# A conditioned convolution step: the old states are loaded and turned during the second dense group instead of under the modulation columns

## The chip, the cores and the metric

The kernel runs on one core of one Trainium2 chip, as one program. The metric is the time of an execution on the device in microseconds. Before the change it is 2838.53 us, the median of three runs (2838.07 to 2838.8).

## The reference

One layer works on 256 prompt rows and 8 x 4 sample rows of 2048 channels. A projection of `c` shifts and scales the rows, a wide matrix makes seven parts of 2048 columns, a width-31 convolution and a width-3 one follow, then output products, LayerNorms and an expert stage that gathers rows of two tables. The sample sequences begin with old states: the last 30 and the last 2 rows of each.

```
mod = silu(c) @ w_mod + b_mod
u = x * (1 + sc1) + sh1
z = u @ w_in                                  # 7 parts of 2048 columns
glu = a_val * sigmoid(a_gate)
ya, new_a = causal_dwconv(buf_a, glu, conv_a_w)      # width 31, buf_a: old state A
yb, new_b = causal_dwconv(buf_b, c_gate * h, conv_b_w)  # width 3, buf_b: old state B
m = (sigmoid(gate_a) * A + sigmoid(gate_b) * B) @ w_o
x = LN1(ALPHA * x + (1 + g1) * m)
x = LN2(ALPHA * x + (1 + g2) * PEER(x * (1 + sc2) + sh2))
```

## The kernel before

Everything lies with channels on the partitions and the 288 rows side by side, so inputs that come by rows are turned first on TensorE (PE), through PSUM, and copied out by VectorE (DVE). PSUM (`ps`) has eight banks.

The program of each engine is written out in order, and semaphores join them. There is no planner; what stands in an engine's text is its order.

- **The modulation columns.** `w_mod` has 24 column blocks of 512; the first eight (`FIRST`), those of `sh1` and `sc1`, are needed before anything else. Each is eight pieces of 512 KB, which GpSimd (POOL) asks for in a ring of seven slots (`modRing`); a slot is free when PE has used its pair (`mod_pair`). For column j and pair p, `mod_pair_of(j, p)` adds into bank 4 + j % 2, and `mod_fold(j)` sums four partial results there. Between the pairs PE turns the small parameters (j = 0) and x (j = 1, 2) in banks 0 to 3, begins group 0 of the dense part there (`early`), and turns the old states in banks 6 and 7 at the places of `STATES_AT`.
- **Dense groups.** `w_in` is used in 28 groups c of 512 columns, each of eight units u. A unit's piece of 512 KB (`raw`, a ring of four) is asked for by SP, split by ScalarE (ACT) into a high part `wH` and by DVE into a low part `wL` (`lo_ready`), and used by 24 matmuls on PE (`weight_unit`, counted in `mm_unit`). Group c adds into banks 4 * (c % 2) and the next three. `psum_free` counts groups that were taken out; group 0 is taken out by ACT (a sigmoid), after its own weight copies for pieces (1,0) to (1,2) and a scaling of xT.
- **The states.** `load_states` on SP asks for 240 rows of state A and 16 of state B, 8 KB each. A round of `turn_states(g)` is twelve turns: for each of four channel blocks, two of state A with 120 rows and one of state B with 16. `take_states(g)` on DVE copies the round into `cyT` in two copies. DVE reads it there at `begin_group`, in group 2 of each of four rounds of seven groups; the first reading is at c = 2, u = 1.

In what follows "(1,5)" is unit 5 of group 1.

Of the kernel before, what the change touches and what calls it, by code (L numbers as in the profile page):

```python
# [29 lines left out]
HA, HB = WA - 1, WB - 1  # L30
# [4 lines left out]
GC = 4  # L35
NG = NCH // GC
UNITS = 8
RING = 4
# [6 lines left out]
NM = 32  # L45
NQ = 7
COLS_FIRST = [NG * which + k for k in range(NG) for which in (1, 0)]
STATES_AT = [(4, 1), (4, 3), (5, 2), (6, 2)]
REST_AT = {c: r for r, c in enumerate([2, 3, 4, 5] + [NQ * g + q for g in range(1, NG) for q in range(4)])}

A_GATE, A_VAL, C_GATE, H_IN, B_GATE, GATE_A, GATE_B = 1, 0, 3, 4, 2, 5, 6
# [64 lines left out]
def hybrid_step(nc, x_prompt, x_sample, state_a, state_b, c_prompt, c_sample, w_mod, b_mod, w_in,  # L116
# [3 lines left out]
    with ExitStack() as ctx:  # L120
# [29 lines left out]
        ident = at("ident", M0 + 29952, [P, P])  # L150
# [75 lines left out]
        ps = ctx.enter_context(nc.psum_tensor("ps", [P, 8, 512], F32))  # L226
# [6 lines left out]
        loaded_state = sem("loaded_state")  # L233
# [109 lines left out]
        def _(sp):  # L343
# [17 lines left out]
            def in_group(g, q):  # L361
                c = NQ * g + q
                col = ORDER[q] * D + g * 512
                for u in range(UNITS):

                    at_least_apart(sp, lo_ready, UNITS * c + u - RING + 1)
                    sp.dma_start(raw[:, u % RING], w_in_v[:, 2 * u:2 * u + 2, bass.ds(col, 512)])\
                      .then_inc(raw_in[u % RING], 16)
                    if isinstance(g, int) and c == 0 and u == RING - 1:
                        load_states()  # L370

            for q in range(NQ):
# [159 lines left out]
        def _(pe):  # L532
# [28 lines left out]
                                             (xsRaw[:, cols(g, n)], SEQ)])  # L561

            def turn_states(g):
                if g == 0:
                    pe.wait_ge(loaded_state, 32)
                pe.wait_ge(turned_out, 8 + g)
                for n in range(GC):
                    for src, at_ in [(stARaw[:, 0, cols(g, n)], 0), (stARaw[:, 1, cols(g, n)], 4 * HA),
                                     (stBRaw[:, cols(g, n)], 8 * HA)]:
                        k = src.shape[0]  # L570
                        at_ += 256 * (n % 2)
                        last = nc.tensor.transpose(ps[:, 6 + n // 2, at_:at_ + k], src, ident[0:k, 0:k])
                last.then_inc(turned, 1)

            def mod_pair_of(j, p):
# [75 lines left out]
            def in_group(c):  # L651

                at_least(pe, psum_free, c - 1)

                if c - 2 in REST_AT:
                    pe.wait_ge(mod_copied, FIRST + REST_AT[c - 2] + 1)
                if c - 3 in REST_AT:
                    pe.wait_ge(mod_out, FIRST + REST_AT[c - 3] + 1)
                for u in range(UNITS):
                    weight_unit(c, c % 2, u)  # L660
                    if c in REST_AT and u % 4 == 0:
                        rest_units(c, u // 2)
                        rest_units(c, u // 2 + 1)
                    if c - 1 in REST_AT and u == 5:
                        rest_fold(c)
# [9 lines left out]
            for j in range(FIRST):  # L675
                for p in range(UNITS // 2):
                    mod_pair_of(j, p)
                    if j == 0:
                        turn_par(p)
                    if j in (1, 2) and p in (0, 2):  # L680
                        turn_x(2 * (j - 1) + p // 2)
                    if j > 0 and p == 1:
                        mod_fold(j - 1)
                    if 3 <= j < 7:
                        early((j - 3) // 2, [4 * ((j - 3) % 2) + p])
                    if j == 7:
                        early(2, [2 * p, 2 * p + 1])
                    if (j, p) in STATES_AT:
                        turn_states(STATES_AT.index((j, p)))
            mod_fold(FIRST - 1)  # L690
            early(3, range(2 * GC))
            pe.wait_ge(mod_out, FIRST)
            pe.wait_ge(turned_out, 12)
            for c in range(1, NIN):
                in_group(c)

# [524 lines left out]
        def _(dve):  # L1221
# [36 lines left out]
            cyA = cyT[:, :, :].rearrange("p (g n) t -> p g (n t)", g=NG)  # L1258

            def take_states(g):  # L1260
                side_ = ps[:, 6:8, :].rearrange("p b (h t) -> p (b h) t", h=2)
                copy_round(8 + g, [
                    (cyA[:, g, 0:GC * 8 * HA].rearrange("p (n t) -> p n t", n=GC), side_[:, :, 0:8 * HA]),
                    (cyA[:, g, GC * 8 * HA:GC * 8 * (HA + HB)].rearrange("p (n t) -> p n t", n=GC),
                     side_[:, :, 8 * HA:8 * (HA + HB)])])

            def take_x(g):
                copy_round(4 + g, [(xT[:, GC * g:GC * g + GC, :], ps[:, 0:4, 0:N])])
# [72 lines left out]
            pre_mod(2)  # L1341
            pre_mod(3)
            early_modulate(1)
            take_states(0)
            split_low_part(0, 1, ybT)
            take_states(1)
            pre_mod(4)
            take_states(2)
            weights(0, 4)
            weights(0, 5)  # L1350
            pre_mod(5)
            early_modulate(2)
            take_states(3)
            split_low_part(0, 2, ybT)
            pre_mod(6)
            weights(0, 6)
# [94 lines left out]
            def in_groups(g, first=False, last=False):  # L1451
                tap = 0
                for q in range(NQ):
                    c = NQ * g + q
                    for u in range(UNITS):
# [5 lines left out]
                            weights(c, u)  # L1461
                        if c == 1 and u == 0:
                            dve.wait_ge(const_ready, 5)
                        if (q, u) in late_units and not first:
                            n = late_units.index((q, u))
                            conv_tap(OWN + n)
                            if n == LATE - 1:
                                taps_done()
# [450 lines left out]
```

## Time and profile before

| | us |
|---|---|
| median of three runs | 2838.53 |
| the profiled execution | 2833.33 |
| its span, first to last instruction | 2831.4 |
| PE busy | 2383.7 (84%) |
| DVE busy | 1742.4 (62%) |
| ACT busy | 654.6 (23%) |
| mean granted PE clock | 0.982 |

The profile is of one execution, whose time is below that of the timed runs; durations are read from it, and differences are put on the median. Times in the rows count from the span's start. PE's matmuls overlap, so a row's busy time may run into the next row's start. "L572" is line 572 of the kernel; PEq, SPq and so on are an engine's instruction queue, and a DMA is booked on the queue that asks for it.

### The profile page before, as it was taken

Reading aid. Unit: us, or ns where it says so; the run is one execution under the profiler, and the core shown is the slowest. Engines: PE = TensorE matmul, PEld = TensorE weight load, DVE = VectorE, ACT = ScalarE, POOL = GpSimd, SP = SyncE. Lnnn points to the kernel's source line nnn. Section 1 sums busy time; section 2 is a strip of 40 time slices with the busy share of each in tenths; the row PEclk is TensorE's granted clock in tenths of the full one; section 3 lists DMA queues with packets and bytes.
Section 4 is the critical chain, followed back from the end, with each engine's and each line's share of the span. In section 5 each row is a group of like instructions: output and inputs, shape, how many; then the busy total and the mean of one; then the engine's idle time right before and its main releaser. Section 6 shows DMA issues by size and latency. Waiting matters only on the chain.

```text
span 2831.4 us, 36954 instructions
## 1 busy us (share of the span) xinstructions
PE 2383.7 (84%) x13736; PEld 1675.7 (59%) x13736; DVE 1742.4 (62%) x3163; ACT 654.6 (23%) x911; POOL 854.2 (30%) x804
## 2 busy tenths in 40 slices
PE   6899999999999999989797777777777777777775
PEld 2499999999999999979742322222222322222222
DVE  2258768768789554547755555555675755555545
ACT  1142333333333453436420111111101101111011
POOL 3212110110110000000454445454344545455442
PEclk9899999999999999999999999999999999999998
DMA  9977775785774655545899999999999999999996
GB/s 305 329 260 268 241 274 197 235 285 185 245 254 138 198 179 178 176 128 185 337 422 422 422 422 421 421 422 422 422 422 418 393 422 422 422 422 422 422 422 285
DMA packets 210206, 910.30 MB, mean 321 GB/s; under 512 B 18918, under 2 KB 18918, under 8 KB 134950
## 3 DMA queue, kind: packets, MB, share of 16 engines
q0 software_dynamic: 112448, 713.35, 62.2%
q1 hardware_dynamic: 97611, 194.98, 21.4%
q8 instruction: 95, 1.56, 0.2%
q14 instruction: 52, 0.42, 0.0%
HBM read 902.09 MB, written 7.86 MB: 321 GB/s over the span
## 4 chain that ended last, share of the span: by engine, by line
PE 48%; DMA 35%; DVE 9%; issue 5%; POOL 1%; ACT 1%; POOLq 0%; DVEq 0%; SPq 0%; ACTq 0%
DMA vRing<-in_peer_v,idxV 22%; PE ps L610 12%; PE ps L614 12%; PE ps L612 12%; DMA uRow<-in_peer_u,idxU 9%; PE ps L859 7%; DMA modRing<-in_w_mod 2%; PE ps L635 2%; DVE uRow L1770 2%; DVE acc L1402 1%; DVE wL L1325 1%; PE ps L585 1%; DMA raw<-in_w_q 1%; DMA uRow<-in_peer_v,idxV 1%; POOL vRing L482 1%
## 5 line engine op out<-in xcount | busy, mean ns | idle before, releaser
L859 PE MATMUL ps<-vRing,diag 128*128 128x512 f32 x2176 | 1009.3, 608 | 348.5 <-DMA vRing<-in_peer_v,idxV 324.8
L859 PEld LDWEIGHTS ps<-vRing,diag 128*128 128x128 f32 x2176 | 397.3, 192 | 955.8 <-issue 842.7
L610 PE MATMUL ps<-actH,wH 128*128 128x288 f32 x2816 | 846.7, 301 | 21.2 <-DVE actL L1297 18.0
L612 PE MATMUL ps<-actL,wH 128*128 128x288 f32 x2816 | 834.6, 296 | 0.0
L614 PE MATMUL ps<-actH,wL 128*128 128x288 f32 x2816 | 831.8, 295 | 0.0
L1325 DVE TENSOR_TENSOR wL<-raw,wH 128x1024 fp32r<-128x1024 f32 x352 | 428.7, 1223 | 347.4 <-ACT wH L906 345.7
L610 PEld LDWEIGHTS ps<-actH,wH 128*128 128x128 f32 x2816 | 530.8, 188 | 48.0 <-issue 32.7
L906 ACT ACTIVATE wH<-raw 128x1024 fp32r<-128x1024 f32 x352 | 372.4, 1060 | 719.9 <-PE ps L614 637.7
L614 PEld LDWEIGHTS ps<-actH,wL 128*128 128x128 f32 x2816 | 533.3, 189 | 0.0
L612 PEld LDWEIGHTS ps<-actL,wH 128*128 128x128 f32 x2816 | 531.7, 189 | 0.1
L482 POOL DMA_INDIRECT vRing<-in_peer_v,idxV x272 | 326.8, 1202 | 481.5 <-PE ps L859 438.6
L1770 DVE SCALAR_TENSOR_TENSOR uRow<-uRow,u2Last 128x2048 f32<-128x2048 f32 x128 | 292.2, 2291 | 237.7 <-DMA uRow<-in_peer_u,idxU 234.3
L475 POOL DMA_INDIRECT uRow<-in_peer_u,idxU x272 | 332.7, 1223 | 221.5 <-DVE uRow L1770 139.9
L1770 DVE SCALAR_TENSOR_TENSOR uRow<-uRow,u2First 128x2048 f32<-128x2048 f32 x112 | 255.5, 2291 | 211.7 <-DMA uRow<-in_peer_u,idxU 207.8
L1402 DVE SCALAR_TENSOR_TENSOR acc<-gluP,wAg,acc 128x256 f32<-128x256 f32 x480 | 230.2, 480 | 0.0
L435 POOL DMA_DIRECT2D restRing<-in_w_mod x128 | 90.4, 711 | 461.9 <-PE ps L635 451.9
L1190 ACT ACT_TABLE_LOAD x18 | 23.1, 1283 | 860.2 <-DVE uRow L1770 860.1
L1402 DVE SCALAR_TENSOR_TENSOR acc<-gluS,wAg,acc 128x32 f32<-128x32 f32 x480 | 118.4, 247 | 0.0
L1770 DVE SCALAR_TENSOR_TENSOR uRow<-uRow,ps 128x2048 f32<-128x2048 f32 x32 | 72.9, 2286 | 51.0 <-DMA uRow<-in_peer_u,idxU 50.1
L1198 ACT ACTIVATE diag<-ident,wts 128x128 f32<-128x128 f32 x288 | 86.1, 387 | 13.3 <-DVE wts L1759 10.1
L585 PE MATMUL ps<-modRing,siluC 128*32 128x512 f32 x256 | 45.2, 789 | 31.8 <-DMA modRing<-in_w_mod 31.8
L417 POOL DMA_DIRECT2D modRing<-in_w_mod x64 | 45.5, 717 | 83.9 <-PE ps L585 82.8
(231 smaller groups left out, 1087.2 us busy)
## 6 DMA issues: line engine op xcount, KB each, us to landing
raw<-in_w_in SPq DMA_DIRECT2D x224, 512.0 KB, 4.2
restRing<-in_w_mod POOLq DMA_DIRECT2D x128, 512.0 KB, 6.9
modRing<-in_w_mod POOLq DMA_DIRECT2D x64, 512.0 KB, 8.4
raw<-in_w_b_out SPq DMA_DIRECT2D x32, 512.0 KB, 3.7
raw<-in_w_a_out SPq DMA_DIRECT2D x32, 512.0 KB, 4.1
raw<-in_w_o SPq DMA_DIRECT2D x32, 512.0 KB, 3.8
raw<-in_w_q SPq DMA_DIRECT2D x32, 512.0 KB, 4.4
uRow<-in_peer_u,idxU POOLq DMA_INDIRECT x288, 16.3
```

Source lines behind the costliest of these rows:

```text
L435: pool.dma_start(restRing[:, v % MRING], w_mod_v[:, k:k + 2, col:col + 512])\
L475: pool.indirect_dma_start(uRing[k % 4][:, :], None, peer_u, bass.IndirectOffsetOnAxis(ap=idxU[:, par_, k:k + 1], axis=0))\
L482: pool.indirect_dma_start(vRing[:, k % 4, :], None, peer_v, bass.IndirectOffsetOnAxis(ap=idxV[:, par_, k:k + 1], axis=0))\
L610: nc.tensor.matmul(out, wh, actH[:, kc, :], start=(kc == 0), stop=False, skip_group_check=True)
L612: nc.tensor.matmul(out, wh, actL[:, kc, :], start=False, stop=False, skip_group_check=True)
L614: mm = nc.tensor.matmul(out, wl, actH[:, kc, :], start=False, stop=(kc == NCH - 1), skip_group_check=True)
L859: mm = nc.tensor.matmul(ps[:, 4 + n, :], diag[:, k, :], vRing[:, k % 4, n * 512:(n + 1) * 512], start=(first and k == 0), stop=True, skip_ ...
L906: nc.scalar.activation(wH[:, u % RING], raw[:, u % RING], ACT.Copy).then_inc(hi_ready, 1)
L1198: nc.scalar.activation(diag[:, k, :], ident[:, :], ACT.Copy, scale=wts[:, par_, k:k + 1]).then_inc(diag_ready, 1)
L1325: V.tensor_tensor(wL[:, u % RING], raw[:, u % RING], wH[:, u % RING].bitcast(F32), ALU.subtract).then_inc(lo_ready, 1)
L1402: chain.link(V.scalar_tensor_tensor(out=out, in0=src, scalar=w, in1=out, op0=ALU.mult, op1=ALU.add))
L1770: V.scalar_tensor_tensor(out=row, in0=row, scalar=1.0, in1=u2_of(t), op0=ALU.mult, op1=ALU.mult, accum_out=dots[:, par_, k:k + 1]).then_in ...
```

## The change

The two state transfers move on SP's queue from behind the first four weight pieces to behind the first piece of group 1. The four rounds of turns leave the modulation columns; two stand in group 1 before unit 2, two before unit 5, in banks 0 to 3, which group 0 has left, at columns 0 or 256. DVE copies two rounds after its piece (1,5) and two after piece (2,0). Group 2, which uses banks 0 to 3 again, waits for the last copy. The wait of SP for the x turns stays.

```diff
-STATES_AT = [(4, 1), (4, 3), (5, 2), (6, 2)]
...
-                    if isinstance(g, int) and c == 0 and u == RING - 1:
+                    if isinstance(g, int) and c == 1 and u == 0:
                         load_states()
...
             def turn_states(g):
-                if g == 0:
-                    pe.wait_ge(loaded_state, 32)
-                pe.wait_ge(turned_out, 8 + g)
                 for n in range(GC):
...
-                        at_ += 256 * (n % 2)
-                        last = nc.tensor.transpose(ps[:, 6 + n // 2, at_:at_ + k], src, ident[0:k, 0:k])
+                        at_ += 256 * (g % 2)
+                        last = nc.tensor.transpose(ps[:, n, at_:at_ + k], src, ident[0:k, 0:k])
...
+                if c == 2:
+                    pe.wait_ge(turned_out, 12)
                 for u in range(UNITS):
+                    if c == 1 and u == 2:
+                        pe.wait_ge(psum_free, 1)
+                        pe.wait_ge(loaded_state, 32)
+                        turn_states(0)
+                        turn_states(1)
+                    if c == 1 and u == 5:
+                        pe.wait_ge(turned_out, 10)
+                        turn_states(2)
+                        turn_states(3)
                     weight_unit(c, c % 2, u)
...
-                    if (j, p) in STATES_AT:
-                        turn_states(STATES_AT.index((j, p)))
             mod_fold(FIRST - 1)
             early(3, range(2 * GC))
             pe.wait_ge(mod_out, FIRST)
-            pe.wait_ge(turned_out, 12)
...
             def take_states(g):
-                side_ = ps[:, 6:8, :].rearrange("p b (h t) -> p (b h) t", h=2)
+                h = 256 * (g % 2)
+                dve.wait_ge(turned, 8 + (g | 1) + 1)
...
-            take_states(0)
             split_low_part(0, 1, ybT)
-            take_states(1)
             pre_mod(4)
-            take_states(2)
             weights(0, 4)
             weights(0, 5)
             pre_mod(5)
             early_modulate(2)
-            take_states(3)
...
+                        if c == 1 and u == 5:
+                            take_states(0)
+                            take_states(1)
+                        if c == 2 and u == 0:
+                            take_states(2)
+                            take_states(3)
```

On SP, before (`raw` are weight pieces, `stARaw` and `stBRaw` the states):

```order
L353 DMA xsRaw<-in_x_sample 32x2048
L367 DMA raw<-in_w_in 128x2x512 x4
L358 DMA stARaw<-in_state_a 120x2x2048 [waits turned]
L359 DMA stBRaw<-in_state_b 16x2048
L367 DMA raw<-in_w_in 128x2x512 [waits lo_ready] x52
```

and after:

```order
L352 DMA xsRaw<-in_x_sample 32x2048
L366 DMA raw<-in_w_in 128x2x512 x4
L366 DMA raw<-in_w_in 128x2x512 [waits lo_ready] x5
L357 DMA stARaw<-in_state_a 120x2x2048 [waits turned]
L358 DMA stBRaw<-in_state_b 16x2048
L366 DMA raw<-in_w_in 128x2x512 [waits lo_ready] x47
```

Five weight pieces that wait for DVE's subtractions now stand in front of the states.

On PE in group 1, after the change, from the last matmuls of unit (1,1) into the first block of turns (`L606` to `L610` are the dense matmuls):

```order
L606 MATMUL ps<-actH,wH 128x288
L608 MATMUL ps<-actL,wH 128x288
L610 MATMUL ps<-actH,wL 128x288
L568 MATMUL ps<-ident,stARaw 128x120 [waits loaded_state,psum_free]
L568 MATMUL ps<-ident,stARaw 128x120
L568 MATMUL ps<-ident,stBRaw 128x16
L568 MATMUL ps<-ident,stARaw 128x120 x2
L606 MATMUL ps<-actH,wH 128x288 [waits lo_ready]
```

Before, only dense matmuls stand in that place; now 24 turns (of which the middle rows, alike, are not all shown) stand between two units, and 24 more before unit (1,5).

On DVE, before, under the modulation columns (`cyT` takes the states, `modT` a modulation column, `wL` a weight piece):

```order
L1229 COPY cyT<-ps 128x960 [waits turned]
L1229 COPY cyT<-ps 128x64 [waits v_chain]
L1256 TENSOR_TENSOR modT<-modT,ps 128x36 [waits mod_folded]
L1229 COPY cyT<-ps 128x960 [waits turned]
L1229 COPY cyT<-ps 128x64 [waits v_chain]
L1325 TENSOR_TENSOR wL<-raw,wH 128x1024 [waits hi_ready] x2
```

and after, in the same place:

```order
L1302 TENSOR_TENSOR actL<-ybT,actH 128x1152 [waits act_hi]
L1260 TENSOR_TENSOR modT<-modT,ps 128x36 [waits mod_folded]
L1330 TENSOR_TENSOR wL<-raw,wH 128x1024 [waits hi_ready] x2
L1260 TENSOR_TENSOR modT<-modT,ps 128x36 [waits mod_folded]
L1289 TENSOR_SCALAR ybT<-xT,modT 128x256 [waits mod_out]
```

The pair of subtractions for pieces (0,4) and (0,5) no longer stands behind copies of the states.

## Rows read from the trace of the kernel before

**Rows 1.** The page's chain of waits: shares of the span by engine.

```profile
PE 48%; DMA 35%; DVE 9%; issue 5%; POOL 1%; ACT 1%; POOLq 0%; DVEq 0%; SPq 0%; ACTq 0%
```

**Rows 2.** Two stretches: length, busy us of engines, granted clock, DMA share, GB/s.

```profile
core 0: us, PE busy (x) PEld busy (x) DVE busy (x) ACT busy (x) POOL busy (x), PEclk, DMA share, GB/s
60.00:142.00 82.00, 64.67 (x408) 37.17 (x400) 24.44 (x41) 12.64 (x15) 24.97 (x37) 0.85 0.95 321
...
163.00:300.00 137.00, 137.00 (x1421) 134.09 (x1420) 100.34 (x237) 40.88 (x44) 24.65 (x36) 1.00 0.81 281
```

**Rows 3.** What PE waited for up to 145 us: total us, times, longest.

```profile
PE ps L585 <- DMA modRing<-in_w_mod: 31.8, 13, 6.6
```

**Rows 4.** The SP queue: start, us, what is asked for.

```profile
59.77 0.36 SPq L358 DMA_DIRECT2D stARaw<-in_state_a  x1
```

**Rows 5.** DMA issues up to 200 us: KB each, us from issue to landing.

```profile
stARaw<-in_state_a SPq DMA_DIRECT2D x1, 1920.0 KB, 18.5
```

**Rows 6.** The SP queue's transfers from 65 to 70 us: packets, MB, share.

```profile
q1 hardware_dynamic: 113, 0.80, 72.6%
```

**Rows 7.** Stretches of 10 us, columns as in rows 2.

```profile
40.00:50.00 10.00, 10.00 (x44) 4.24 (x40) 2.65 (x3) 0.00 (x0) 2.82 (x4) 1.00 0.77 278
...
70.00:80.00 10.00, 3.47 (x19) 1.60 (x19) 0.19 (x1) 0.00 (x0) 0.92 (x2) 0.65 1.01 245
80.00:90.00 10.00, 7.17 (x34) 3.79 (x33) 0.00 (x0) 0.60 (x1) 4.23 (x6) 0.67 1.03 387
...
100.00:110.00 10.00, 10.00 (x75) 5.83 (x73) 1.68 (x4) 2.49 (x3) 5.24 (x8) 0.99 0.89 308
110.00:120.00 10.00, 10.00 (x76) 6.02 (x68) 4.21 (x6) 0.60 (x1) 5.54 (x8) 1.00 0.98 352
```

**Rows 8.** PE in order of time: start, us, form, count, idle time before and releaser.

```profile
77.77 1.93 PE L585 MATMUL ps<-modRing,siluC 128*32 128x512 f32 x8 [6.53 <-DMA modRing<-in_w_mod]
...
129.25 1.07 PE L585 MATMUL ps<-modRing,siluC 128*32 128x512 f32 x8 [1.49 <-DMA modRing<-in_w_mod]
...
141.18 0.95 PE L596 MATMUL ps<-sel,modZ 128*128 128x9 f32 x8
```

**Rows 9.** The chain of waits in order of time: start, us, what (x instructions).

```profile
45.34 3.44 PE ps L546 x12
...
52.35 2.23 PE ps L546 x12
...
94.35 3.04 PE ps L572 x12
...
102.70 1.92 PE ps L572 x12
...
848.98 2.32 DVE acc L1402 x8
...
1187.70 1.75 PE ps L736 x16
```

**Rows 10.** ACT at the start of group 1, columns as in rows 8.

```profile
155.62 1.13 ACT L964 ACTIVATE tmp<-ps 128x1152 f32<-128x1152 f32 x1 [0.77 <-PE ps L614]
...
158.88 1.06 ACT L906 ACTIVATE wH<-raw 128x1024 fp32r<-128x1024 f32 x1 [1.18 <-PE ps L614]
162.08 1.06 ACT L906 ACTIVATE wH<-raw 128x1024 fp32r<-128x1024 f32 x1 [2.14 <-PE ps L614]
```

**Rows 11.** DVE under the columns, as in rows 8.

```profile
108.64 0.19 DVE L1256 TENSOR_TENSOR modT<-modT,ps 128x36 f32<-128x36 f32 x1 [2.56 <-PE ps L596]
113.43 1.42 DVE L1229 COPY cyT<-ps 128x960 f32<-128x960 f32 x2 [4.60 <-PE ps L572]
114.76 2.35 DVE L1325 TENSOR_TENSOR wL<-raw,wH 128x1024 fp32r<-128x1024 f32 x2
```

**Rows 12.** A dense stretch with the 16 key turns, columns as in rows 2.

```profile
1150.00:1200.00 50.00, 50.00 (x380) 50.00 (x379) 24.53 (x27) 19.10 (x18) 0.00 (x0) 1.00 0.56 180
```

**Rows 13.** A stretch at a lower granted clock, columns as in rows 2.

```profile
65.00:67.50 2.50, 1.74 (x10) 1.40 (x14) 2.43 (x3) 1.69 (x2) 0.00 (x0) 0.72 1.03 221
67.50:70.00 2.50, 2.50 (x15) 0.90 (x7) 0.64 (x1) 0.00 (x0) 0.49 (x1) 0.60 1.00 227
```

More of the change, by code:

```diff
@@ L1260, in take_states @@
             def take_states(g):
-                side_ = ps[:, 6:8, :].rearrange("p b (h t) -> p (b h) t", h=2)
+                h = 256 * (g % 2)
+                dve.wait_ge(turned, 8 + (g | 1) + 1)
                 copy_round(8 + g, [
-                    (cyA[:, g, 0:GC * 8 * HA].rearrange("p (n t) -> p n t", n=GC), side_[:, :, 0:8 * HA]),
+                    (cyA[:, g, 0:GC * 8 * HA].rearrange("p (n t) -> p n t", n=GC), ps[:, 0:4, h:h + 8 * HA]),
                     (cyA[:, g, GC * 8 * HA:GC * 8 * (HA + HB)].rearrange("p (n t) -> p n t", n=GC),
-                     side_[:, :, 8 * HA:8 * (HA + HB)])])
+                     ps[:, 0:4, h + 8 * HA:h + 8 * (HA + HB)])])
             def take_x(g):
```

## The prediction

> **What bounds the kernel now.** I read the chain of waits first, then the table of stretches, then what ends the idle time of TensorE (PE) and of the SP queue. Over the whole span the chain lies on PE for 48% and on DMA for 35% [rows 1]. Two stretches matter. From 60 to 142 us, the modulation columns, the DMA engines are 0.95 busy and PE 64.67 of 82 us. From 163 to 300 us, in the dense groups, PE is busy 137.00 of 137 us [rows 2]. So the first is paced by DMA with PE close behind, the second by PE alone. Before 145 us PE waits 31.8 us, in 13 waits, for the column ring [rows 3].
>
> The old states enter in the first stretch. SP asks for them at 59.77 us [rows 4], and the big transfer lands 18.5 us later [rows 5]. On the way the SP queue takes 72.6% of the engines' time [rows 6], and the chip moves 245 GB/s from 70 to 80 us against 387 from 80 to 90, at the same busy share of about 1 [rows 7]: the states are a slow transfer as well as an extra one. PE then stands 6.53 us for a column at 77.77 us, and in no later row of the columns does it stand that long [rows 8].
>
> **The change, part by part.** Three things move: two transfers on SP's queue, four rounds of 12 turns on PE, and eight copies on VectorE (DVE). Nothing is dropped, so the sum is what the dense stretch must now carry less what the early stretch gives back.
>
> *What the dense stretch pays.* A round is 1.92 us on the chain at the full clock and 3.04 at the low one [rows 9]. With the step to the next matmul I count 2.0. Four rounds are 8.0 us, now between the units of group 1, where PE has no idle time to take them in. The chain follows PE from there until DVE takes it over at 848.98 us [rows 9], so nothing absorbs them: ScalarE (ACT) and DVE prepare a weight piece when PE has freed its slot, and move back with PE. From below, at the rate of the 16 key turns that took 1.75 us [rows 9], 48 turns are 5.3 us. From above, four rounds at the low clock are 4 x 3.04 = 12.2. I take 8.0, the rate of the same rounds at the full clock, since the dense groups run at it.
>
> *The waits that the change adds.* PE now waits at the third unit of group 1 for group 0's banks and for the states. ACT empties the banks with the 1.13 us sigmoid that starts at 155.62. Its copy for piece (1,5) starts at 162.08, when PE has finished unit (1,1), so PE comes 5.3 us after the banks are free [rows 10]. Cost 0; if the sigmoid were late, PE would stand with all of group 1 behind it, for 1.1 us at most. DVE's copies are 1.42 us a round [rows 11], 2.8 a place, with weight piece (1,6) queued behind them. The rounds end 4.0 us after unit (1,1), the copies at 6.8. That piece needs unit (1,2), which ends at 4.0 + 3.2 = 7.2, a unit being 162.08 - 158.88 = 3.2 us, and then ACT's 1.06 us copy [rows 10]. So they are hidden with 1.5 us left. PE's second stop needs the first copies, done at 6.8, and PE is there at 4.0 + 3 x 3.2 = 13.6. Group 2 needs the last copies three units, 9.6 us, after its second stop. All 0, and at most one set of copies, 2.8 us, if that cover fails.
>
> *What the early stretch gives back.* Two candidates. First, four rounds leave PE: three of them lie on the chain, one of 3.04 and two of 1.92 us [rows 9], 6.9 together; the fourth stood between two column waits. Second, the states no longer slow the columns from 60 to 78 us. But they stay inside the stretch: SP asks for them behind the first weight piece of group 1, which needs the first DVE subtraction of the pair at 114.76. That pair stood behind a state copy at 113.43, and without it only behind the modulation add at 108.64 [rows 11]. Without the states the columns run ahead by the bytes missing meanwhile: 387 - 245 GB/s for some 14 us is 2.0 MB, with the states' own 2.1 MB (256 rows of 8 KB) 4.1 MB, or 10.6 us at 387 GB/s. The ask then comes near 108.64 + 1.2 - 10.6 = 99 us. Some 20 of the 64 column pieces, 27 us of transfer, are still to be used then, and the states go in between with the share they had before. The lead is handed back, in a new long wait of PE between 100 and 120 us. The pair that began column 7 at 129.25, after a wait for DMA, is again set by the same total of bytes. What can be gained is idle time of the engines: shares of 0.89 and 0.98 from 100 to 120 us make 1.1 + 0.2 = 1.3 us [rows 7]. From 129.25 to the end of the last fold at 142.1 us PE runs without a wait [rows 8] and has no turn, so that tail keeps its length. Lower end 0 (bytes alone count), upper end 6.9 + 1.3 = 8.2 (the turns go, the idle time too, and nothing replaces them). I take 1.5, near the idle time, because a DMA wait stands at the start of that tail.
>
> *The clock.* Twelve turns of x took 3.44 us at 45.34 and 2.23 us at 52.35 [rows 9]: the first at 1.2 GHz, the second at 2.4, though PE was busy 10.00 of 10 us from 40 to 50 (the granted clock reads 1.00 there, and I go by the durations) [rows 7]. So a stretch of turns did not bring the clock up. Against that, the 16 key turns inside dense matmuls left the granted clock at 1.00 from 1150 to 1200 us [rows 12]. The new places are longer: two rounds, 4.0 us, twice. A low stretch costs as at 65 to 70 us, where granted clocks of 0.72 and 0.60 make 1.4 + 2.0 = 3.4 us at half rate [rows 13], so 1.7 us lost. I count one such fall; the ends are none and both, 2 x (1.7 + 1.1), the 1.1 being a round at the low clock less one at the full.
>
> The Trainium skill, "TensorE: Matmul & The Clock Gate", section "Part 4: PE-mode transpose", says that transposing does not engage the full clock, since it does not count as PE-busy in the same way; by that rule both places fall. The x turns agree, the key turns do not decide it.
>
> **Sum.** 8.0 - 1.5 + 1.7 = +8.2 us. The profiled execution took 2833.33 us (span 2831.4 and 1.9 around it), so 2841.5 on its scale. The median of the timed runs lies 5.2 us above it: 2838.53 + 8.2 = 2846.7 us is the forecast.
>
> **Rivals.**
> 1. *The clock holds* in both places. The key turns speak for it, the x turns against. 8.0 - 1.5 = +6.5 us, 2845.0.
> 2. *The clock falls in both places*, with a round of each at the low clock: 8.0 - 1.5 + 2 x 2.8 = +12.1 us, 2850.6. The length of the new blocks speaks for it; that no dense stretch of before has such a block leaves it open.
> 3. *Not slower: the early stretch keeps its lead.* The states, asked for later, pass without starving the columns, and both the 6.9 us of chain turns and the 1.3 us of idle engines are gained: 8.0 - 8.2 = -0.2 us, 2838.3. It decides the outcome if the pair of 129.25 us starts before about 123. For it: the rounds at 94.35 and 102.70 are on the chain, so PE was the later one there. Against it: the busy share of the DMA engines was 0.89 and more in those same stretches.
> 4. *The states land late*, and PE stands at the third unit of group 1. Every us after 162 costs one; a landing at 172 would make 2856.7. Against it: an ask at 99 and twice the 18.5 us come to 136.
>
> **How the numbers follow.** Chances: forecast 0.36, rival 1 0.27, rival 2 0.14, rival 3 0.20, rival 4 0.03. A measurement of this kernel can tell about 0.2%, 5.7 us, from no change, so 2832.9 to 2844.2 us counts as the same. Of rival 3, 0.05 falls below that and 0.15 into it; of rival 1, which lies 0.8 us beyond the border, I give 0.17 to "same", and of the forecast 0.02. So faster 0.05, same 0.34, slower 0.61. The range of 2839.5 to 2852 us leaves out the far half of rival 3, rival 4 and the upper end of rival 2; the forecast's own range is 2844.5 to 2849.
>
> **What would show it.** In the profile after: no state transfer near 60 us and no column wait of 6 us at 72 to 78; the states asked for near 95 to 105 us behind nine weight pieces, and a long column wait soon after; column 7 one or two us earlier; 48 turns in two blocks of about 4 us inside group 1 with no wait in front; a granted clock below 1.00 for one stretch between 160 and 185 us. I am wrong if column 7 starts over 5 us earlier, if the states are asked for after the columns are done, or if PE waits at either block.

## The result, and the profile after

The changed kernel takes 2845.11 us (median of 18 runs, 2837.99 to 2847.72), the kernel before 2837.80 us in the same series (18 runs, 2834.32 to 2842.32). The ratio is 1.0024, interval [1.0017, 1.0031]: slower by 6.8 us, 4.8 to 8.8. The forecast was +8.2 us, 1.0029. The profiled execution of the changed kernel took 2845.48 us with a span of 2843.4.

In the page's chain DMA and POOL stand one point higher each and PE where it was, which says little [rows 1]:

```profile
PE 48%; DMA 36%; DVE 9%; issue 5%; POOL 2%; ACT 1%; POOLq 0%; DVEq 0%; SPq 0%; ACTq 0%
```

The two stretches say more. PE is less busy under the columns, 58.31 us where it was 64.67, and as busy as before in the dense groups, but there at a granted clock of 0.99 [rows 2]:

```profile
60.00:142.00 82.00, 58.31 (x352) 32.60 (x352) 18.69 (x36) 13.41 (x16) 24.39 (x37) 0.81 0.93 316
...
163.00:300.00 137.00, 137.00 (x1400) 132.34 (x1399) 99.08 (x229) 39.46 (x41) 21.50 (x31) 0.99 0.74 256
```

SP now asks for the states at 94.59 us instead of 59.77 [rows 4]:

```profile
94.59 0.48 SPq L357 DMA_DIRECT2D stARaw<-in_state_a  x1
```

The large transfer lands 20.6 us after the ask, 18.5 before [rows 5], and the small one, asked for at 95.11, after 23.6:

```profile
stARaw<-in_state_a SPq DMA_DIRECT2D x1, 1920.0 KB, 20.6
stBRaw<-in_state_b SPq DMA_DIRECT2D x1, 128.0 KB, 23.6
```

The idle time of PE for the column ring, 31.8 us in 13 waits before [rows 3], is 39.6 in 15:

```profile
PE ps L581 <- DMA modRing<-in_w_mod: 39.6, 15, 6.6
```

In order of time (start, us, form, count, idle time before it) the wait of 6.53 us at 77.77 [rows 8] is gone, and two others stand later, behind the new place of the load:

```profile
108.31 1.94 PE L581 MATMUL ps<-modRing,siluC 128*32 128x512 f32 x8 [6.28 <-DMA modRing<-in_w_mod]
...
119.25 1.94 PE L581 MATMUL ps<-modRing,siluC 128*32 128x512 f32 x8 [5.56 <-DMA modRing<-in_w_mod]
126.14 1.06 PE L581 MATMUL ps<-modRing,siluC 128*32 128x512 f32 x8
...
143.83 0.61 PE L606 MATMUL ps<-actH,wH 128*128 128x288 f32 x1 [4.81 <-DVE actL L1302]
```

Column 7 begins at 126.14 instead of 129.25. The last row is a mark that I use for every kernel below: the first matmul after the wait of 4.8 us that all of them have in front of the last part of group 0. In the trace of before it is this one, 3.1 us later:

```profile
146.94 0.61 PE L610 MATMUL ps<-actH,wH 128*128 128x288 f32 x1 [4.81 <-DVE actL L1297]
```

The slow transfer has moved along with the load. From 70 to 80 us the chip moves 387 GB/s where it was 245, and 242 and 266 from 100 to 120 where it was 308 and 352 [rows 7]; the last row here is the stretch with the second block of turns in it and what follows at once:

```profile
70.00:80.00 10.00, 6.09 (x38) 3.48 (x34) 0.00 (x0) 0.60 (x1) 3.98 (x6) 0.89 1.03 387
...
100.00:110.00 10.00, 3.72 (x22) 1.19 (x22) 0.00 (x0) 0.00 (x0) 1.41 (x2) 0.75 1.03 242
110.00:120.00 10.00, 4.44 (x22) 3.40 (x22) 3.42 (x8) 1.16 (x1) 1.41 (x2) 0.50 1.01 266
...
170.00:180.00 10.00, 10.00 (x59) 8.41 (x58) 5.03 (x6) 2.12 (x2) 0.00 (x0) 0.84 0.52 157
```

The chain of waits (start, us, what) has the turns as two pieces, and then the first 64 matmuls of L631, my second mark:

```profile
159.37 3.98 PE ps L568 x24
...
173.14 4.17 PE ps L568 x24
...
191.58 1.88 PE ps L631 x64
```

The same mark in the chain of before:

```profile
184.38 1.88 PE ps L635 x64
```

So the time went here. At the first mark the changed kernel is 146.94 - 143.83 = 3.1 us ahead, at the second 191.58 - 184.38 = 7.2 us behind. Between the marks it takes 47.75 us where before takes 37.44, 10.3 more: 3.98 + 4.17 = 8.15 in the two pieces, 10 x (1 - 0.84) = 1.6 at the lower granted clock, and 0.6 besides. Most of the 0.6 is no part of the change. Right behind the wait at mark 1 both kernels run for some us at the lower clock, and in these two executions not equally long: over the first 8 us the granted clock is 0.65 in the changed kernel,

```profile
143.83:151.83 8.00, 8.00 (x41) 8.00 (x42) 3.08 (x3) 6.33 (x4) 0.56 (x1) 0.65 0.72 260
```

and 0.72 in before, which makes 8 x 0.07 = 0.56 us:

```profile
146.94:154.94 8.00, 8.00 (x45) 8.00 (x46) 3.44 (x3) 6.73 (x4) 0.56 (x1) 0.72 0.69 251
```

The 7.2 us at the second mark are the size of the change in the medians, though a mark of one execution is known to a few us only (below). The two profiled spans differ by 12.0 us; the other 4.8 arise after the second mark, and since single executions of either kernel spread over 8 to 10 us, I take nothing from them.

### The profile page after: what moved, and what is told of

Its sections match the earlier page's. It is cut to its first block, busy times and chain, and to the rows that moved or that the text cites. A ratio compares the mean times of both kernels' runs of the same rounds, so it can differ in the third digit from the quotient of the medians.

```text
span 2843.4 us, 36958 instructions
## 1 busy us (share of the span) xinstructions
PE 2386.1 (84%) x13736; PEld 1677.4 (59%) x13736; DVE 1741.9 (61%) x3163; ACT 654.9 (23%) x911; POOL 857.0 (30%) x804
## 4 chain that ended last, share of the span: by engine, by line
PE 48%; DMA 36%; DVE 9%; issue 5%; POOL 2%; ACT 1%; POOLq 0%; DVEq 0%; SPq 0%; ACTq 0%
DMA vRing<-in_peer_v,idxV 23%; PE ps L606 12%; PE ps L610 12%; PE ps L608 11%; DMA uRow<-in_peer_u,idxU 9%; PE ps L863 7%; DMA modRing<-in_w_mod 3%; PE ps L631 2%; DVE uRow L1777 1%; DVE acc L1403 1%; DVE wL L1330 1%; PE ps L581 1%; DMA raw<-in_w_q 1%; DMA uRow<-in_peer_v,idxV 1%; POOL vRing L481 1%
## 5 line engine op out<-in xcount | busy, mean ns | idle before, releaser
L606 PE MATMUL ps<-actH,wH 128*128 128x288 f32 x2816 | 847.8, 301 | 19.1 <-DVE actL L1302 15.3
L610 PE MATMUL ps<-actH,wL 128*128 128x288 f32 x2816 | 832.0, 295 | 0.0
L606 PEld LDWEIGHTS ps<-actH,wH 128*128 128x128 f32 x2816 | 531.7, 189 | 46.7 <-issue 34.0
L610 PEld LDWEIGHTS ps<-actH,wL 128*128 128x128 f32 x2816 | 534.2, 190 | 0.0
L581 PE MATMUL ps<-modRing,siluC 128*32 128x512 f32 x256 | 45.1, 786 | 39.7 <-DMA modRing<-in_w_mod 39.6
```

The costliest lines, as they stand in the source:

```text
L606: nc.tensor.matmul(out, wh, actH[:, kc, :], start=(kc == 0), stop=False, skip_group_check=True)
L610: mm = nc.tensor.matmul(out, wl, actH[:, kc, :], start=False, stop=(kc == NCH - 1), skip_group_check=True)
```

## The experiments

The tables and rows below are from one profiled execution of each kernel, the ratios from its timed runs against runs of the kernel before on the same chip. Times are us; "between" is the second mark less the first, "clock" the granted clock of the first 8 us behind mark 1, and "rest" is "between" less 8 x (1 - clock), so without what the low stretch behind the wait cost in that execution.

```
kernel                              mark 1   mark 2  between  clock  rest   ratio to before, interval
before                              146.94   184.38    37.44   0.72  35.2   1
changed                             143.83   191.58    47.75   0.65  45.0   1.0024 [1.0017, 1.0031]
1 load early, turns late            143.71   189.18    45.47   0.77  43.6   1.0015 [1.0006, 1.0025]
2 changed, 44 of 48 turns out       140.90   179.87    38.97   0.62  35.9   0.9986 [0.9977, 0.9995]
3 changed, rounds spread            145.91   191.64    45.73   0.74  43.7   1.0023 [1.0012, 1.0034]
4 load behind the columns           128.74   174.56    45.82   0.71  43.5   0.9981 [0.9971, 0.9991]
5 before, 33 of 48 turns out        144.39   181.95    37.56   0.70  35.2   0.9996 [0.9987, 1.0005]
6 before, no load                   134.54   172.40    37.86   0.66  35.1   0.9967 [0.9954, 0.9979]
7 as 4, rounds spread               133.01   179.41    46.40   0.65  43.6   0.9972 [0.9961, 0.9983]
8 changed, other rows per transfer  138.47   184.11    45.64   0.74  43.6   1.0013 [1.0003, 1.0024]
9 before, rows packed               140.24   178.23    37.99   0.64  35.1   0.9973 [0.9963, 0.9983]
10 as 7, rows packed                131.99   172.73    40.74   0.74  38.7   0.9947 [0.9934, 0.9960]
```

One caution on this table: the changed kernel and numbers 2 and 3 run the same code up to mark 1, and reach it at 143.83, 140.90 and 145.91; numbers 4 and 7 share theirs as well, and reach it at 128.74 and 133.01. So mark 1 of a single execution is known to some 5 us only. What lies between the marks is steady once the clock behind mark 1 is taken out. The four kernels without turns there have a rest of 35.1 to 35.2, and numbers 1, 3, 4, 7 and 8, with 48 turns there, three for each channel block, 43.5 to 43.7: the turns cost 8.3 to 8.5 us. The changed kernel's 45.0 holds the 1.6 us of the later fall of the clock besides.

**1. Only the turns moved.** The load goes back to its place of before.

```
-                    if isinstance(g, int) and c == 1 and u == 0:
+                    if isinstance(g, int) and c == 0 and u == RING - 1:
                         load_states()
```

> The changed kernel with one part undone: SP asks for the states at the old place, behind the first four weight pieces; the turns stay in group 1. Theory (the total of bytes sets the start of column 7, wherever in the stretch the states pass): the long column waits are back at 70 to 80 us and gone from 100 to 120, column 7 starts at 125 to 129 us, and the time is the changed kernel's within 3 us, +5 to +10 us on before. Rival (asking later is itself what made the columns end 3.1 us sooner): column 7 starts at 129 us or later and the time is 3 us or more above the changed kernel's. Second rival (PE paced the columns): column 7 starts before 123, for the chain turns are gone.

Measured: 2842.46 us against 2839.56. As the theory had it, the long column wait is back near 78 us (7.43 us), none between 100 and 120 is over 2.1, and column 7 begins at 126.02. Mark 1 is where the changed kernel has it (143.71 and 143.83): no difference between the two places of the load in the column stretch can be told, within the scatter of some 5 us. The blocks are 3.98 us each in the chain, and the granted clock does not fall behind them:

```profile
158.43 3.98 PE ps L568 x24
...
172.20 3.98 PE ps L568 x24
```

The stretch that read 0.84 in the changed kernel:

```profile
170.00:180.00 10.00, 10.00 (x70) 8.54 (x69) 5.12 (x6) 1.55 (x3) 0.00 (x0) 1.00 0.48 149
```

Between the marks it is 8.03 us longer than before, 8.4 by the rest; the two blocks are 7.96 of it. The medians of this kernel and the changed one can't be told apart (their intervals overlap).

**2. The turns left out.** Each round of the changed kernel turns only the 16 rows of its last channel block; the other 44 of 48 turns are left out, with all waits and copies kept (both rounds of a place write the same columns).

```
-                for n in range(GC):
-                    for src, at_ in [(stARaw[:, 0, cols(g, n)], 0), (stARaw[:, 1, cols(g, n)], 4 * HA),
-                                     (stBRaw[:, cols(g, n)], 8 * HA)]:
+                for n in range(GC - 1, GC):
+                    for src, at_ in [(stBRaw[:, cols(g, n)], 8 * HA)]:
```

> The changed kernel with 44 of the 48 turns left out: one turn of 16 rows is left in each round, so most of the copied states are not the states. Theory (the turns are paid in full in the dense groups): 4 x (2.0 - 0.2) = 7 us less than the changed kernel, and the low stretch of the clock behind the second block gone, 1 to 2 us more; so -2 to +1 us on before. Rival (part of the turns fits beside the dense matmuls, and what is paid is the stop itself): at most 4 us less than the changed kernel, +3 us or more on before.

Measured: 2832.61 us, 0.14% below before where the changed kernel is 0.24% above: 0.38%, 10.8 us, some 3 either way. The turns cost no less than they last, 44/48 of 8.15 = 7.5 us; the surplus of 3 is not more than the uncertainty. Between the marks only 1.5 us over before are left, half of them the clock behind mark 1. Without the turns the change would gain 4 us (1.4 to 6.5): that is its early give-back, as the timed runs see it.

**3. The rounds spread.** One round each before units 2, 3, 5 and 6 of group 1, instead of two before units 2 and 5; DVE's copies come one unit later.

```
                     if c == 1 and u == 2:
                         ...
                         turn_states(0)
+                    if c == 1 and u == 3:
                         turn_states(1)
                     if c == 1 and u == 5:
                         ...
                         turn_states(2)
+                    if c == 1 and u == 6:
                         turn_states(3)
```

> The changed kernel with one round in front of each of units 2, 3, 5 and 6 of group 1 instead of two and two; the copies follow one piece later. Theory (blocks of 4 us make the clock fall, single rounds don't): granted clock 1.00 all through 155 to 190 us, four rounds of 2.0 us each, and 0.5 to 2 us less than the changed kernel. Rival (the clock falls for other reasons, or each stop has its own cost): the same time or up to 1.5 us more.

Measured: 2845.02 us, the ratio of the changed kernel. In the chain the rounds are four pieces of 1.92 us, of which this is the first, and in the stretch of the third and fourth the granted clock is 1.00, as in the next:

```profile
160.82 1.92 PE ps L568 x12
```

```profile
170.00:180.00 10.00, 10.00 (x73) 9.19 (x71) 3.60 (x4) 2.12 (x2) 0.00 (x0) 1.00 0.53 173
```

So a round costs 1.92 us in this place too, and cutting the blocks in half gains nothing that the timed runs can see. That does not show what the theory says, that blocks of 4 us make the clock fall: number 1 has such blocks and no fall.

**4. The load behind the last column.** SP asks for the states behind the fourth weight piece of group 1 instead of the first; the turns stay as changed.

```
-                    if isinstance(g, int) and c == 1 and u == 0:
+                    if isinstance(g, int) and c == 1 and u == RING - 1:
                         load_states()
```

> The changed kernel with SP asking for the states three weight pieces later, behind piece (1,3), which waits for the last subtraction of group 0. Theory (bytes set the columns' end, and the states take about 10 us of the engines there): no column wait over 3 us after 95 us, the states land at 140 to 155 us, before PE's stop, column 7 starts at 115 to 120 us, and the time is 5 to 9 us below the changed kernel's, between -2 and +2 us on before. Rival (PE is next in line, with 13 us for each column's four pairs): 2 to 3 us at most. Second rival (the states land late, beside the saving of xT, and PE waits at unit 2): no gain, and a wait there in the profile.

Measured: 2832.42 us, faster than both kernels, by 5.4 us than before (2.6 to 8.2) and by 0.43% (12 us) than the changed one: more than the theory's -2 to +2 and 5 to 9. Column 7 begins at 111.05, before the 115 to 120 expected. The ask stands at 118.82 us:

```profile
118.82 0.48 SPq L357 DMA_DIRECT2D stARaw<-in_state_a  x1
```

Mark 1, again with only the usual wait:

```profile
128.74 0.61 PE L606 MATMUL ps<-actH,wH 128*128 128x288 f32 x1 [4.81 <-DVE actL L1302]
```

From there the blocks cost what they cost elsewhere (45.82 between the marks). The large transfer lands 14.6 us after the ask, at 133.4 (expected 140 to 155), and PE comes for the states at 143.8 without a wait. So the changed kernel's loss was avoidable: between the load's two places inside the column stretch no run tells a difference, and behind it PE does not wait for it. Whether it costs something else there isn't shown; no run has the late turns without the load.

**5. Before, with few turns.** Rounds 1 to 3 of the kernel before make one turn of twelve.

```
-                for n in range(GC):
+                for n in range(GC if g == 0 else 1):
                     for src, at_ in [(stARaw[:, 0, cols(g, n)], 0), (stARaw[:, 1, cols(g, n)], 4 * HA),
-                                     (stBRaw[:, cols(g, n)], 8 * HA)]:
+                                     (stBRaw[:, cols(g, n)], 8 * HA)][0 if g == 0 else 2:]:
```

> The kernel before, with 33 of the 48 turns of the states left out (rounds 1 to 3 turn one row of 12 each; the waits, the copies and the load stay, so the rows of state that are not turned are wrong). It asks what the turns themselves cost while they stood between the modulation columns. Theory A (in the first 145 us the DMA engines' bytes set the pace, and TensorE's work between columns lies in idle time): between 0 and 3 us less than the kernel before. Theory B (TensorE's own time between columns counts, and the 3.1 us by which the changed kernel reaches the second dense group earlier are the turns): 5 to 7 us less, as the turns take about 1.6 us a round there plus their waits on the copies. The first L606 matmul at 288 columns tells the same in the profile: 146.9 us in the kernel before; 144 to 147 by A, 140 to 142 by B.

Measured: 2836.16 us against 2837.72; the interval, 3.7 us less to 1.4 more, has no change in it and excludes the 5 to 7 us of theory B. Mark 1 comes 2.55 us earlier, inside the scatter:

```profile
144.39 0.61 PE L610 MATMUL ps<-actH,wH 128*128 128x288 f32 x1 [4.81 <-DVE actL L1297]
```

Under the columns most of PE's turns lay in time that the transfers took anyway: the 33 turns, 33/48 of 8.4 = 5.8 us in a dense group, cost 1.1 us there and 3.7 at most.

**6. Before, without the load.** The two transfers and PE's wait for them are left out; the turns read what lay there.

```
                 sp.wait_ge(turned, 8)
-                sp.dma_start(stARaw[:, :, :], state_a.rearrange("(h q) d -> q h d", h=2)).then_inc(loaded_state, 16)
-                sp.dma_start(stBRaw[:, :], state_b).then_inc(loaded_state, 16)
```

> The kernel before with the two transfers of the states left out (2.05 MB; SP's wait in front of them stays, and the turns read the rows of x that lay there, so the states are wrong). It asks what the transfer costs where it stood in before. The version with the load behind the last column gained about 12 us on the changed kernel. Theory A (all of that is the transfer's share of the DMA engines ahead of the columns): 9 to 13 us less than the kernel before, with the first L606 matmul at 130 to 135 us instead of 146.9. Theory B (only its bytes count, at the 387 GB/s of the stretches beside it: 2.05 MB are 5.3 us): 4 to 6 us less, the first L606 matmul at 140 to 143 us.

Measured: 2826.79 us against 2837.72, 0.33% or 9.4 us less by the ratio, 6.0 to 13.1 by the interval. Mark 1 stands 12.4 us earlier than in before:

```profile
134.54 0.61 PE L606 MATMUL ps<-actH,wH 128*128 128x288 f32 x1 [4.81 <-DVE actL L1293]
```

Theory A, by the mark clearly and by the time just so: the load costs more than 2.05 MB at 387 GB/s, 5.3 us, would.

**7. The late load with spread rounds.** Numbers 3 and 4 together.

> The version with the load behind the last column of the stretch, and its four rounds of turns spread: one round each before units 2, 3, 5 and 6 of the second dense group instead of two before units 2 and 5. Theory A (a round costs TensorE its 2.0 us wherever it stands, and the granted clock does not fall behind a block of two): the same as the version with two blocks within 0.1%, 0.998 of the kernel before. Theory B (a block of 4 us lets the granted clock fall once, 1.7 us): 0.06% less than the version with two blocks, 0.9975 of the kernel before. The granted clock in the 40 us behind the first dense matmul tells the two apart better than the time.

Measured: 2830.30 us, 0.9972 [0.9961, 0.9983], where number 4 had 0.9981 [0.9971, 0.9991]: no difference can be told, and the granted clock is 1.00 from 140 to 180 us in both, so there was no fall to save: theory A. A round, in order of time, is four such trios, and the next channel block starts 0.46 us (148.89 - 148.43) behind:

```profile
148.43 0.37 PE L568 MATMUL ps<-ident,stARaw 120*128 120x120 f32 x2
148.73 0.23 PE L568 MATMUL ps<-ident,stBRaw 16*128 16x16 f32 x1
148.89 0.42 PE L568 MATMUL ps<-ident,stARaw 120*128 120x120 f32 x2
```

**8. Other rows per transfer.** State a's 240 rows are loaded as 128 and 112 partitions, not as twice 120.

```
-                sp.dma_start(stARaw[:, :, :], state_a.rearrange("(h q) d -> q h d", h=2)).then_inc(loaded_state, 16)
+                sp.dma_start(stARaw[:, 0, :], state_a[0:P, :]).then_inc(loaded_state, 16)
+                sp.dma_start(stARaw[0:8 * HA - P, 1, :], state_a[P:8 * HA, :]).then_inc(loaded_state, 16)
```

> The changed kernel with state a's 240 rows loaded as 128 and 112 partitions instead of twice 120 in one transfer: the same bytes and the same turns in number (8 per round of 128 and 112 rows instead of 120 and 120). In the changed kernel the 1.92 MB took 20.6 us to land. Theory A (the 120 partitions leave one of the DMA engines out and the transfer is slow by its shape): it lands in 14 to 18 us, and the kernel is 1 to 4 us less than the changed one, 1.001 to 1.002 of the kernel before. Theory B (it is slow because it shares the engines with columns and weights, whatever its shape): 19 to 22 us, and the time of the changed kernel, 1.002 to 1.003 of the kernel before.

Measured: 2840.95 us against 2837.72. Asked for at 94.56 us, the parts land after 13.6 and 15.0 us, not 20.6:

```profile
stARaw<-in_state_a SPq DMA_DIRECT2D x1, 1024.0 KB, 13.6
stARaw<-in_state_a SPq DMA_DIRECT2D x1, 896.0 KB, 15.0
```

The stretch from 100 to 110 us, in which the load is under way in both kernels, moves 299 GB/s in place of 242, at about the same busy share:

```profile
100.00:110.00 10.00, 5.91 (x28) 4.05 (x28) 2.00 (x7) 0.00 (x0) 2.82 (x4) 0.75 1.02 299
```

The landing speaks for theory A, the transfer was slow by its shape; but its reason, that 120 partitions leave one DMA engine out, isn't shown by any run. The time can't decide: the kernel's gain on the changed one, 0.11% or 3 us, lies in A's range, and the two intervals overlap.

**9. Before, with the rows packed.** The 240 rows of state a and the 16 of state b are 256 rows, two tiles of 128: three transfers (128, 112 and 16 rows) as in number 8, and 8 turns in a round instead of 12.

```
+                sp.dma_start(stARaw[8 * HA - P:P, 1, :], state_b).then_inc(loaded_state, 16)
...
-                    for src, at_ in [(stARaw[:, 0, cols(g, n)], 0), (stARaw[:, 1, cols(g, n)], 4 * HA),
-                                     (stBRaw[:, cols(g, n)], 8 * HA)]:
+                    for src, at_ in [(stARaw[:, 0, cols(g, n)], 0), (stARaw[:, 1, cols(g, n)], P)]:
```

> The kernel before with its load and turns where they were, but the 240 rows of state a and the 16 of state b packed into two tiles of 128 partitions: three transfers (128, 112 and 16 rows) instead of two, and 8 turns in a round instead of 12, with the same bytes. The kernel before without the load was 9.4 us shorter, and without three quarters of its turns 1.1 us (not told from nothing). Theory A (most of the load's cost is its shape: 20.6 us in the changed kernel for twice 120 rows, 13.6 and 15.0 us for 128 and 112 rows): 2 to 5 us less than the kernel before, ratio 0.998 to 0.9995, landing in 11 to 14 us instead of 18.5. Theory B (the cost is the bytes, the shape only changes when they land): within 1.5 us of the kernel before.

Measured: 2830.33 us against 2837.13, 0.27% or 7.7 us less, 4.8 to 10.5: theory B is out, and it is more than theory A's 2 to 5. Mark 1 stands 6.7 us earlier than in before. The two parts of state a land after 9.0 and 14.0 us instead of 18.5. How much of the 7.7 is the transfers and how much the 16 turns fewer isn't separated; by number 5, where 33 turns fewer were worth 1.1 us and 3.7 at most, the turns can be the smaller part of it.

**10. The late load, spread and packed.** Numbers 7 and 9 together.

> The version with the load behind the last column and the turns spread over four units of the second dense group, with the rows packed in the same way: 8 turns in a round instead of 12. Theory A (the turns stand in full on TensorE's path there, 0.166 us each): 16 turns fewer are 2.7 us less than the same version unpacked, ratio 0.996 to 0.9965 of the kernel before (0.9972 unpacked); a round of 8 takes 1.3 to 1.45 us in the chain where one of 12 took 1.92. Theory B (the short turns of 16 rows cost next to nothing and the others set the time): 0 to 1 us less, 0.997; a round takes 1.7 to 1.9 us. Nothing waits for the load there, so its shape should not matter to the time.

Measured: 2821.91 us against 2837.13, 0.9947 [0.9934, 0.9960]: 15 us less than the kernel before and the fastest of all. Theory B is out and theory A's size was missed: 7 us less than number 7 by the ratios, not 2.7, and the 8 turns of a round take 0.87 us in the chain, not 1.3 to 1.45. The turns are 4 x (1.92 - 0.87) = 4.2 us of the 7; the other 3 are not more than the uncertainty.

```profile
150.97 0.87 PE ps L568 x8
...
172.73 1.89 PE ps L631 x64
```

By the rest it takes 3.5 us more than before, and the four rounds are 3.5 of chain, so they are still paid in full, but at less than half.

## Why the prediction was right, step by step

**The dense stretch pays the turns: right in size and place.** Forecast 8.0 us; 8.15 in the changed kernel's chain, 7.96 in number 1's, and 8.3 to 8.5 by the rest of the five kernels with these turns. Number 2 shows it from the other side: without 44 of the turns 0.7 us of the rest over before are left.

**The added waits cost nothing: right.** PE's only wait between 143 and 200 us is the 4.8 us that before has as well. ACT's sigmoid starts at 153.01 us and takes 1.13, so the banks are free at 154.1, and the turns come at 159.4. DVE's copies are issued as forecast, four of a place together, 2.74 us (forecast 2.8), each behind the block of PE that it needs:

```profile
163.39 2.74 DVE L1233 COPY cyT<-ps 128x960 f32<-128x960 f32 x4 [1.61 <-PE ps L568]
...
177.35 2.74 DVE L1233 COPY cyT<-ps 128x960 f32<-128x960 f32 x4 [1.79 <-PE ps L568]
```

**The early stretch gives back little: right in kind, the size rather too small.** Forecast 1.5 us with bounds of 0 and 8.2; the marks show 3.1, with a scatter of some 5 us, and number 2 about 4 (1.4 to 6.5). The reasoning held at each step that can be read: the ask forecast for 99 us came at 94.59, the lead of 10.6 us that the absent load gives is the 9.4 by ratio and 12.4 by mark of number 6, and it was handed back in two waits of 6.28 and 5.56 us at 108 and 119, where I expected one. Column 7 was forecast one or two us earlier and came 3.1 earlier; in numbers 2 and 3, with the same code up to there, it begins at 123.20 and 128.22, so one execution's start of it tests little. Number 5 shows why the 6.9 us of turns that the chain of before showed on PE were not gained: without 33 of these turns the kernel is 1.1 us shorter, not told from nothing. A chain names what was late last, and here a column was right behind it.

**One fall of the clock, 1.7 us: seen in the profile and of that size, but not a property of the change.** The changed kernel shows one fall, 0.84 from 170 to 180 us, 1.6 us. But numbers 1, 4 and 8 have the same two blocks, of 3.98 us each, and their granted clock reads 1.00 in every stretch of 10 us from the first block to well behind the second. So rival 1, the clock that holds, describes three of four profiled executions, and rival 2, a fall in both places, none. The Trainium skill, "TensorE: Matmul & The Clock Gate", section "Part 4: PE-mode transpose", says that transposes do not count as PE-busy in the same way; by that rule both places should have fallen each time. These traces do not agree: of eight blocks one was followed by a fall. What set that one off is open. The x turns, which the prediction counted for the rule, were a weak witness: at the start of the kernel the column pairs ran as slowly as they did, 1.93 us where the pair at 54.51 us takes 1.07, and PE waited between them as well, as here:

```profile
34.43 1.93 PE L585 MATMUL ps<-modRing,siluC 128*32 128x512 f32 x8 [1.61 <-DMA modRing<-in_w_mod]
```

**The sum.** Forecast +8.2, measured +6.8 (4.8 to 8.8). With the sizes now known, about 8.4 for the turns, 3 to 4 back and between 0 and 1.6 for the clock, it comes to 4 to 7. That the total came out so near is in part luck: the early stretch seems to have given back some 2 us more than the 1.5 forecast, and the 1.7 for the clock, which one of the four profiled kernels with such blocks shows, stood against it. The forecast and rival 1 (+6.5) both lie in the measured interval, so the time doesn't tell them apart; the traces of numbers 1, 4 and 8 speak for rival 1. Rivals 2 (+12.1) and 3 (-0.2) are out by the time. Rival 4 is out by the trace: the states have landed at 95.11 + 23.6 = 118.7, and PE comes for them at 159.

**Where the expected gain of such a change lies.** The load was the dear part of the old place, 9.4 us (6.0 to 13.1, number 6), and the turns the cheap one, about 1 (number 5). The change moves the turns to where they are paid in full and leaves the load among the columns. Number 4 moves the load behind the columns, and the balance turns: about -9.4 for the load, -1 to -4 for the turns' old place, +8.4 for the new one, so -2 to -5, measured -5.4 (-8.2 to -2.6).

## What to carry to other kernels

In this kernel PE's work was cheap where PE waits for transfers and paid in full where it never waits; the load was the other way round. When a step consists of a transfer and the work on it, price the two parts in both places, and move each by itself. Before reading a few us off one execution's timeline, compare executions that run the same code up to that point.

## What the runs showed of the hardware that was not expected

The shape of a transfer set its rate, and the busy share does not show it. Twice 120 partitions of 8 KB rows moved with the DMA engines busy throughout (1.03 and 1.01) and 242 to 266 GB/s in all. From 65 to 70 us the SP queue of number 9, where 128 rows come first, takes the same share of the engines as in before [rows 6] and moves 1.30 MB with it instead of 0.80; from 70 to 75 us, with the 128 rows landed (60.53 + 9.0 = 69.5) and the 112 still under way, it is as slow as with 120 (packets, MB, share):

```profile
q1 hardware_dynamic: 175, 1.30, 72.6%
...
q1 hardware_dynamic: 123, 0.66, 58.6%
```

That is 0.80 / 0.726 = 1.10 MB for a full share with 120 rows, 1.79 with 128 and 1.13 with 112. So the division into two transfers alone is not what made it faster; why 112 and 120 rows are slow isn't shown. Packed in this way, with turns to match, the kernel before is 0.27% faster [0.17%, 0.37%] without anything being moved.

A turn of 16 rows costs about as much as a full one, and the full ones beside it cost more than among themselves. A trio of 120, 120 and 16 rows takes 0.46 to 0.52 us from start to start, of which the short turn has 0.16 (number 7 above); two turns of 128 rows take 0.22, as the eight of a round in number 10 are 0.87 in the chain. With 128, 112 and 16 rows, number 8, a block of 24 was 3.98 us, as with 120:

```profile
153.35 3.98 PE ps L569 x24
167.13 3.98 PE ps L569 x24
```

Nor is it that the full turns have fewer than 128 rows: the x turns of before, two of 128 rows and one of 32, take 0.54 us from trio to trio at a granted clock of 1.00, and the pair has 0.37 of it:

```profile
52.88 0.44 PE L546 MATMUL ps<-ident,xRaw 128*128 128x128 f32 x2
53.25 0.25 PE L546 MATMUL ps<-ident,xsRaw 32*128 32x32 f32 x1
53.42 0.44 PE L546 MATMUL ps<-ident,xRaw 128*128 128x128 f32 x2
```

The 0.109 us a turn of number 10 is the rate of the 16 key turns of before [rows 9], 1.75 us, which had served as the lower bound only.
